# Key tile dealt out in single blocks, and two pg tiles instead of three turned by VectorE

### What is the reference?

```python
proj = jnp.einsum('btd,de->bte', hn, w_in)          # q, k: 2 column tiles of 512 each, v: 4, og: 4
...
o = gla_chunked(qh, kh, vh, g_fwd) + flip_t(gla_chunked(...))     # 4 heads
...
gate = jax.nn.sigmoid(jnp.einsum('btd,de->bte', rmsnorm(h, ple_norm[i]), ple_w_gate[i]))   # "pg"
h = h + gate * jnp.einsum('btk,kd->btd', p[i], ple_w_proj[i])
return rmsnorm(h, final_norm)                        # its result is turned and feeds the second block
```

### Which lines change?

The turning of the fourth key tile (tile 3 of "qk") goes from four sets of four blocks, in four granules of value tiles 1 and 2, to sixteen single blocks, one in every granule of these two tiles. The third key tile is turned where it was. Of the "pg" tiles VectorE turns two, with each set of four blocks one granule earlier; the third is transposed by TensorE, like the fourth.

```diff
-BY_VECTOR = {"y": 3, "wo": 3, "f2o": 3, "pg": 3, "ya": 4, "pm": 3}
+BY_VECTOR = {"y": 3, "wo": 3, "f2o": 3, "pg": 2, "ya": 4, "pm": 3}
...
-                         else 8 * (job.t0 + n - first - i - 1) + j - 6 if name == "pg"
+                         else 8 * (job.t0 + n - first - i - 1) + j - 5 if name == "pg"
...
-        KEY_TURNS = {("qk", 3, 5): (2, 0), ("qk", 3, 7): (2, 1), ("v", 0, 0): (2, 2), ("v", 0, 2): (2, 3),
-                     ("v", 1, 3): (3, 0), ("v", 1, 5): (3, 1), ("v", 1, 7): (3, 2), ("v", 2, 1): (3, 3)}
+        KEY_TURNS = {("qk", 3, 5): (2, 0, 4), ("qk", 3, 7): (2, 4, 8), ("v", 0, 0): (2, 8, 12), ("v", 0, 2): (2, 12, 16)}
+        KEY_TURNS.update({("v", 1 + u // 8, u % 8): (3, u, u + 1) for u in range(16)})
...
-            def turn_keys(n, a):
+            def turn_keys(n, first, end):
 
                 for t in range(2):
                     dve.wait_ge(evac[t], E(J["qk"], n))
-                own = slice(32 * a, 32 * a + 32)
-                columns = stage[own].rearrange("p t (f b c) -> p t f b c", f=4, c=32)
                 tokens = qkT[:, 4 * n:4 * n + 4, :].rearrange("p f (t a c) -> p t f a c", t=2, c=32)
-                for b in range(4):
+                for u in range(first, end):
+                    a, b = u // 4, u % 4
+                    columns = stage[32 * a:32 * a + 32].rearrange("p t (f b c) -> p t f b c", f=4, c=32)
                     ins = nc.vector.transpose(tokens[32 * b:32 * b + 32, :, :, a, :], columns[:, :, :, b, :])
-                if a == 3:
+                if end == 16:
                     ins.then_inc(key_turned, 1)
```

### Where does the old version spend its time?

How to read it: one execution, slowest core, us unless ns; L and a number is a source line. 1 busy time by engine, 2 the same in 40 slices (tenths; PEclk the granted TensorE clock), 3 DMA queues, 4 the chain that set the end, 5 groups by cost and what they waited for, 6 DMA issues and landing times.

```text
span 2225.1 us, 27440 instructions
## 1 busy us (share of the span) xinstructions
PE 2204.5 (99%) x9964; PEld 1823.6 (82%) x9964; DVE 1533.3 (69%) x2221; ACT 1057.4 (48%) x1319; POOL 29.7 (1%) x44
## 2 busy tenths in 40 slices
PE   8999999999999999999999999999999999999998
PEld 7878888888888888888888788888888888888887
DVE  6787697877766457777778846777555559645865
ACT  5554455544444334444455545444445555553443
POOL 0000000000000000000000100000000000000000
PEclk9999999999999999999999999999999999999999
DMA  8654466666666666666666656565655556766653
GB/s 271 177 161 115 141 218 194 192 195 192 194 192 196 191 195 192 194 193 190 188 215 193 183 155 189 172 201 176 203 175 170 170 161 194 203 191 208 196 190 113
DMA packets 282907, 413.93 MB, mean 186 GB/s; under 512 B 21056, under 2 KB 145868, under 8 KB 282284
## 3 DMA queue, kind: packets, MB, share of 16 engines
q1 hardware_dynamic: 281790, 408.55, 60.9%
q10 hardware_dynamic: 1008, 3.94, 0.5%
HBM read 410.33 MB, written 2.10 MB: 185 GB/s over the span
## 4 chain that ended last, share of the span: by engine, by line
PE 89%; DVE 3%; issue 1%; ACT 1%; DVEq 0%; POOLq 0%; POOL 0%; ACTq 0%
PE acc L1139 28%; PE acc L1140 28%; PE acc L1141 28%; PE mx L1280 1%; DVE w_lo L1452 1%; DVE stage L1609 1%; PE tp L1157 1%; PE tp L1291 1%; PE mx L1318 1%; DVE xa_lo L1641 1%; ACT w_hi L722 0%; DVE H L1985 0%; ACT xa_hi L752 0%; PE mx L1120 0%; PE mx L1119 0%
## 5 line engine op out<-in xcount | busy, mean ns | idle before, releaser
L1452 DVE TENSOR_TENSOR w_lo<-raw,w_hi 128x1024 fp32r<-128x1024 f32 x768 | 936.3, 1223 | 574.3 <-ACT w_hi L722 570.7
L722 ACT CAST w_hi<-raw 128x1024 fp32r<-128x1024 f32 x768 | 801.9, 1048 | 929.7 <-PE acc L1141 920.7
L1139 PE MATMUL acc<-w_hi,xa_hi 128*128 128x512 f32 x2240 | 881.1, 393 | 0.8 <-DVE w_lo L1452 0.8
L1141 PE MATMUL acc<-w_hi,xa_lo 128*128 128x512 f32 x2240 | 872.1, 389 | 0.0
L1140 PE MATMUL acc<-w_lo,xa_hi 128*128 128x512 f32 x2240 | 871.7, 389 | 0.0
L1141 PEld LDWEIGHTS acc<-w_hi,xa_lo 128*128 128x128 f32 x2240 | 420.4, 188 | 88.4
L1139 PEld LDWEIGHTS acc<-w_hi,xa_hi 128*128 128x128 f32 x2240 | 420.8, 188 | 87.2 <-issue 2.1
L1140 PEld LDWEIGHTS acc<-w_lo,xa_hi 128*128 128x128 f32 x2240 | 420.8, 188 | 85.8 <-issue 1.0
L1139 PE MATMUL acc<-w_hi,xb_hi 128*128 128x512 f32 x384 | 150.5, 392 | 2.0 <-DVE w_lo L1452 2.0
L1140 PE MATMUL acc<-w_lo,xb_hi 128*128 128x512 f32 x384 | 150.1, 391 | 0.0
L1141 PE MATMUL acc<-w_hi,xb_lo 128*128 128x512 f32 x384 | 150.0, 391 | 0.0
(11 more groups left out here) (272 smaller groups left out, 1166.9 us busy)
## 6 DMA issues: line engine op xcount, KB each, us to landing
raw<-in_w_in SPq DMA_DIRECT2D x192, 512.0 KB, 3.9
raw<-in_ffn_w_in SPq DMA_DIRECT2D x352, 256.0 KB, 2.9
raw<-in_gla_w_in SPq DMA_DIRECT2D x96, 512.0 KB, 3.9
raw<-in_ffn_w_out SPq DMA_DIRECT2D x88, 512.0 KB, 3.6
raw<-in_w_in SPq DMA_DIRECT2D x128, 256.0 KB, 3.0
raw<-in_gla_w_out SPq DMA_DIRECT2D x32, 512.0 KB, 4.1
raw<-in_ple_w_gate SPq DMA_DIRECT2D x32, 512.0 KB, 4.1
raw<-in_w_proj_mlstm SPq DMA_DIRECT2D x32, 512.0 KB, 3.8
```

What stands on the lines that cost most here:

```text
L722: nc.scalar.copy(w_hi[:, hl, 0:kc * job.w], raw[:, slot, 0:kc * job.w]).then_inc(hi_ready, 1)
L1139: nc.tensor.matmul(a[t][:, 0:w], xh, hi, start=first, stop=False)
L1141: ins = nc.tensor.matmul(a[t][:, 0:w], xl, hi, start=False, stop=last)
L1452: nc.vector.tensor_tensor(w_lo[:, hl, 0:kc * job.w], raw[:, slot, 0:kc * job.w], w_hi[:, hl, 0:kc * job.w].bitcast(F32), ALU.subtract) \
```

### How fast was the old version?

| | before |
|---|---|
| median of 3 runs | 2226.26 us (2225.41 to 2226.41) |
| profiled execution | 2227.13 us, span 2225.1 us |
| TensorE matmul (PE) busy | 2204.5 us, 99% |
| VectorE (DVE) busy | 1533.3 us, 69% |
| ScalarE (ACT) busy | 1057.4 us, 48% |
| granted TensorE clock | 0.998 |
| HBM read | 410.33 MB |

### What was expected?

TensorE, busy 99% of the span, was taken to bound the kernel, so only its gaps could be won. Key tile -2.5 us and pg tiles -0.4 us sum to -2.9 us, giving 2223.3 us, range 2221.4 to 2225.2.

### What happened to the run time?

Change in run time: -0.25%.

| | before | after |
|---|---|---|
| median of 8 runs each | 2226.15 us (2225.1 to 2228.27) | 2220.19 us (2219.9 to 2221.76) |
| ratio, 95% interval | | 0.9975 [0.9965, 0.9984] |
| span of the profiled execution | 2225.1 us | 2219.3 us |
| TensorE matmul busy | 2204.5 us | 2203.8 us |
| VectorE busy | 1533.3 us | 1526.5 us |

The gain is 0.27%, twice what was forecast and outside the range.

What follows compares the result with a forecast made beforehand.

Steps and rivals of the forecast that it cites:

- Key tile: Value tiles 1 and 2: single-block turns win back 3.08 us of stalls, leave 0.25 and add 0.3, net -2.5 us.
- TensorE idles once for w_lo: Around the pg tiles: one wait of 0.77 us, with 0.5 us ahead of the last tile's transposes; both (1.3 us) should close.
- VectorE falls behind: During the pg tiles: VectorE comes late; fewer turns, the others a granule earlier, keep its lead and close 1.3 us of gaps.
- The transposes on TensorE: In the pg tiles: TensorE takes on eight transposes, 1.06 us busy with the tail under the next matmul, costing 0.9 us.
- no gain over 0.2%: Whole kernel: all gaps named sum to 4.4 us, so a gain over 0.2% (4.5 us) got a chance of 0.08.

### Why was the prediction right for the key tile and wrong for the pg tiles?

The main cause of the 6.0 us is in the pg tiles, the four column tiles of the gated projection. There VectorE came late with w_lo, the weights' rest after rounding, because ScalarE, which makes the rounded weights w_hi, first stood waiting for the last of the blocks that VectorE turned (transposed). With the turns a granule earlier (a granule is the weights of twelve matmuls) ScalarE's wait in the last pg tile fell from 5.44 to 3.52 us, VectorE's for w_hi from 1.46 to 0.33 us per tile, and TensorE's wait of 1.79 us went. The pg part alone took 4.1 us off (2221.89 against 2225.95 us), the key part alone 2.2 us (2223.75 us). The prediction had it the other way round, 0.4 and 2.5 us, and 2.9 us in all. ScalarE at the turned blocks in the last pg tile, in the kernel before and in the kernel after:

```profile
1226.24 1.71 ACT L752 ACTIVATE xa_hi<-stage,vec 128x256 fp32r<-128x256 f32 x4 [5.44 <-DVE stage L1609]
...
1222.16 1.71 ACT L752 ACTIVATE xa_hi<-stage,vec 128x256 fp32r<-128x256 f32 x4 [3.52 <-DVE stage L1609]
```

**Key tile: right, a little too good.** Value tiles 1 and 2 are the column tiles that host the attention of heads 0 and 1. The prediction put the loss in value tile 1 at 1.58 us for one step and 1.50 us for the next six, from sets of four transposes (1.77 us) ahead of w_lo and X, and said single blocks would leave 0.25 us of it and cost 0.3 us in value tile 2. Value tile 1 became 2.48 us shorter and value tile 2 0.55 us longer (33.40 to 30.92, 33.99 to 34.54 us): -1.93 us where -2.5 was forecast. Of the losses, the first step kept 145.10 - 141.08 - 3.65 = 0.37 us and the next six 22.12 - 21.88 = 0.24 us, and the turns of value tile 2 fell, among others, on a granule in which VectorE already scales the head's output (1.40 us): TensorE waited 0.34 us there.

**The step that failed: "TensorE idles once for w_lo" in the pg tiles.** From that the prediction took 1.3 us as all that could be won there (0.77 us, and 0.5 us ahead of the last tile's transposes). TensorE idled twice. The list of what TensorE waited for, in the kernel before between 1150 and 1300 us, says so (waited for: us in total, times, longest):

```profile
PE acc L1139 <- DVE w_lo L1452: 2.6, 2, 1.8
PE tp L1157 <- issue: 0.5, 1, 0.5
```

The prediction took the 0.8 us one, which the timeline showed near 1259 us, in the tile of "ub" behind the pg tiles, and left out the longer, at 1235.07 us in the last pg tile. Counting start to start against the 0.227 us of a matmul, TensorE lost 1.95 us in that wait, 1.73 us in the eleven steps behind it (seven of them 0.42 to 0.43 us long), 1.01 us at 1259.53 us with the step behind it, and 0.66 us ahead of the last transposes: 5.35 us, where the prediction had 1.3 us. The change removed all of it and gave back 0.73 us in short waits beside the earlier turns and 1.05 us for TensorE's eight transposes (with 0.14 us of wait): 5.35 - 0.73 - 1.05 = 3.57 us. The stretch from the last transposes ahead of the pg tiles to the first pooling window became 3.63 us shorter, 116.08 to 112.45 us.

**"VectorE falls behind" was right; why it did was not asked.** A tile of pg takes TensorE 96 x 0.227 = 21.8 us, while in the kernel before VectorE's xa_lo (a turned tile's rest after rounding) of one tile begins 1230.06 - 1205.69 = 24.37 us after the last, 2.6 us more; its lead was used up in the last pg tile, tile 3, before the third tile's turns. So the smaller number of turned tiles couldn't help there. With two tiles turned, at the old granules, the wait of 1.8 us stayed and the stretch was 114.37 us; with three tiles, each a granule earlier, it went and the stretch was 113.23 us; with both 112.45 us, against 116.08 us before. The early granule is the larger lever: 2.85 us alone, against 1.7 us for the smaller number alone. It works because ScalarE, which rounds the turned tile and only then the next weights, stood 5.44 us for the last turn; VectorE then waited 1.46 us per tile for w_hi, and 0.33 us with the turns a granule earlier. With two tiles turned at the old granules and the rounding moved a granule later, the same wait went as well, and the stretch was 111.49 us (the kernel 2220.99 us). In the kernel after, VectorE still falls behind: its xa_lo of one tile begins 1225.98 - 1202.58 = 23.40 us after the last, 1.6 us more than TensorE needs. TensorE has only short waits there, 0.73 us in all.

**The transposes on TensorE: right.** 0.9 us was forecast for the eight of the third pg tile; 0.91 us is what they took besides the 0.14 us of wait. The result that they turn was not late for them: no wait is recorded ahead of them.

**The forecast of "no gain over 0.2%" fell with the missing wait.** It was argued that all gaps named sum to 4.4 us. The gaps named were not all the gaps: in the pg tiles and just behind them 5.35 us were lost and 1.3 us named.

### What carries over to other kernels?

Before a gain is sized, add up every wait of the stage's bounding engine in the list of waits, and find each one in the timeline: a wait of 1.8 us and what followed it were worth more than everything else in this change. Where an in-order engine first takes up another's result and then prepares the next operand, put a granule of slack between the end of the one and the start of the other; here it gave 2.85 us, with short waits of TensorE in exchange (0.73 us in the kernel after), while moving one tile's turns to another engine gave 1.7 us alone and 0.78 us on top of it. Work dealt out in the smallest pieces over granules with slack (0.44 us each) cost TensorE 0.37 + 0.24 us in value tile 1 and 0.55 us in value tile 2; the same work in sets of four (1.8 us each) stood in front of its next operand and cost 3.08 us in value tile 1.

### What did the runs show of the hardware?

**The clock after a short wait.** The kernel before in slices of 2 us around its long wait (length; busy us and instructions of PE, PEld, DVE, ACT, POOL; then the granted clock as a share of 2.4 GHz, DMA share, GB/s):

```profile
1233.00:1235.00 2.00, 0.28 (x2) 0.00 (x0) 2.00 (x5) 0.00 (x0) 0.00 (x0) 1.00 0.07 27
1235.00:1237.00 2.00, 1.93 (x6) 1.57 (x7) 2.00 (x4) 1.25 (x3) 0.00 (x0) 0.70 0.37 74
1237.00:1239.00 2.00, 2.00 (x6) 1.52 (x6) 2.00 (x4) 2.00 (x5) 0.00 (x0) 0.50 0.80 232
1239.00:1241.00 2.00, 2.00 (x10) 1.64 (x9) 1.96 (x5) 1.91 (x6) 0.00 (x0) 0.94 0.80 243
```

and of the kernel with two tiles at the old granules, around the same wait:

```profile
1231.00:1233.00 2.00, 0.42 (x2) 0.00 (x0) 2.00 (x4) 0.00 (x0) 0.00 (x0) 1.00 0.14 52
1233.00:1235.00 2.00, 1.81 (x8) 1.51 (x9) 2.00 (x4) 1.14 (x3) 0.00 (x0) 1.00 0.36 55
```

Nearly the same wait of TensorE (1.79 and 1.77 us) was followed by the lower of the clock's two levels, 1.2 GHz (granted clock 0.50), in one run and not in the other (1.00). The steps of 0.43 us agree with the Trainium skill, "TensorE: Matmul & The Clock Gate", section "Wait — 56ns, not 53.3ns?", by which matmuls at the lower clock start N / 1.2 GHz apart, 427 ns for 512 columns. In the profiled run of before the slow matmuls seem to have cost little by themselves: VectorE was behind anyhow, and with the key part alone, where no slow ones followed the first wait, the wait in ub tile 0 was 1.81 us in place of 0.77. That is argued from two traces; no run held the clock.

**GpSimd and VectorE in each other's way.** Per pg tile GpSimd multiplies the gates (line 680). In pg tiles 2 and 3 of every kernel with the old place of the rounding, one xa_lo of VectorE runs into it. Timelines of the kernel before, GpSimd, then VectorE:

```profile
1230.27 2.54 POOL L680 TENSOR_TENSOR gates<-gates,PPJ 128x1024 f32<-128x1024 f32 x1 [21.83 <-ACT gates L820]
```

```profile
1230.46 2.63 DVE L1641 SCALAR_TENSOR_TENSOR xa_lo<-stage,vec,xa_hi 128x256 fp32r<-128x256 f32 x1
```

The usual one takes 0.48 us. This one ends 0.3 us after GpSimd's. With the rounding a granule later, four xa_lo took 1.66 us in place of 3.83, but w_lo now met GpSimd: one took 2.02 us in pg tile 2 and one 3.43 us in pg tile 3, where the usual one takes 1.23 us, and GpSimd's multiply took 3.34 us. The traces agree with the Trainium skill, "SBUF — State Buffer", section "SBUF: two separate sides", by which a VectorE operation with two SBUF inputs and a GpSimd operation that reads SBUF exclude each other, the later one waiting for the whole of the earlier. Moving the rounding thus won 2.2 - 0.8 = 1.4 us of VectorE in pg tile 2 and nothing in pg tile 3. With the turns a granule earlier the four xa_lo still took 3.81 us and TensorE's long wait went all the same, so the collision needn't go for that; how much of the long wait it made was not tried by itself.
